# Grouped attention: values stationary, probabilities of two row tiles moving in three products

**Profiler page.** The page is one execution under the profiler, slowest core; times in us unless marked ns, Lnnn a source line. Parts: engine busy times, 40 slices in busy tenths (PEclk is TensorE's granted clock), DMA queues, the critical chain, the costliest instruction groups (busy, mean ns, idle before and its releaser), DMA issues. The chain is left out here.

```text
span 4463.6 us, 58916 instructions
## 1 busy us (share of the span) xinstructions
PE 4129.8 (93%) x23047; PEld 3515.8 (79%) x23047; DVE 2054.2 (46%) x3469; ACT 1966.8 (44%) x3237; POOL 1121.9 (25%) x600
## 2 busy tenths in 40 slices
PE   8989998699959999997999996698999999999998
PEld 6879996567647777876999996697888768888886
DVE  4359773377653333214566568555234224000353
ACT  5248765367664545224555554344323233111232
POOL 0034330000032322112333324210641112122342
PEclk9989998799979999998999997898999999999999
DMA  3744215489863222322111111111653114222342
GB/s 125 255 116 105 48 39 209 182 363 421 370 206 112 86 84 76 98 72 85 44 35 59 35 55 57 57 48 63 228 180 115 66 52 146 66 76 71 130 146 102
DMA packets 299811, 544.95 MB, mean 122 GB/s; under 512 B 81763, under 2 KB 172771, under 8 KB 288483
## 3 DMA queue, kind: packets, MB, share of 16 engines
q1 hardware_dynamic: 281916, 476.13, 31.8%
q10 hardware_dynamic: 10416, 38.80, 2.2%
q0 software_dynamic: 7200, 26.22, 1.5%
HBM read 399.06 MB, written 142.02 MB: 121 GB/s over the span
## 5 line engine op out<-in xcount | busy, mean ns | idle before, releaser
L3482 POOL TENSOR_TENSOR end_w_lo<-end_w_raw,end_w_hi 128x1024 fp32r<-128x1024 f32 x144 | 353.6, 2465 | 835.6 <-ACT end_w_hi L3671 835.5
L3914 PE MATMUL end_ps<-end_xT_hi,end_w_hi 128*128 128x512 f32 (+1 forms) x896 | 344.9, 385 | 4.2 <-DVE end_xT_lo L3511 2.4
L3914 PE MATMUL end_ps<-end_xT_lo,end_w_hi 128*128 128x512 f32 (+1 forms) x896 | 342.9, 383 | 0.0
L3914 PE MATMUL end_ps<-end_xT_hi,end_w_lo 128*128 128x512 f32 (+1 forms) x896 | 342.9, 383 | 0.0
L3671 ACT ACTIVATE end_w_hi<-end_w_raw 128x1024 fp32r<-128x1024 f32 x144 | 149.8, 1054 | 269.1 <-PE end_ps L3914 140.0
L2827 POOL TENSOR_TENSOR mid_w_lo<-mid_w_raw,mid_w_hi 128x1024 fp32r<-128x1024 f32 (+1 forms) x64 | 153.6, 2405 | 406.0 <-ACT mid_w_hi L3015 406.0
L3185 PE MATMUL mid_ps<-mid_w_hi,mid_xT_hi 128*128 128x512 f32 x576 | 229.4, 398 | 1.7 <-DVE mid_xT_lo L2889 1.7
L3185 PE MATMUL mid_ps<-mid_w_hi,mid_xT_lo 128*128 128x512 f32 x576 | 225.0, 391 | 0.0
L3185 PE MATMUL mid_ps<-mid_w_lo,mid_xT_hi 128*128 128x512 f32 x576 | 224.9, 390 | 0.0
L3643 DVE TENSOR_TENSOR end_rows<-end_rows,end_ps 128x512 f32<-128x512 f32 x44 | 30.3, 688 | 417.5 <-PE end_ps L3914 417.5
L3914 PE MATMUL end_ps<-end_w_hi,end_xT_hi 128*128 128x512 f32 x544 | 214.4, 394 | 0.0
(11 more groups left out here) (563 smaller groups left out, 10862.9 us busy)
## 6 DMA issues: line engine op xcount, KB each, us to landing
moe_wgu<-in_w_gate_up SPq DMA_DIRECT2D x34, 2048.0 KB, 11.9
moe_wd<-in_w_down SPq DMA_DIRECT2D x34, 1024.0 KB, 14.3
mid_w_raw<-in_w_in SPq DMA_DIRECT2D x60, 512.0 KB, 4.0
end_w_raw<-in_w_ffn_in SPq DMA_DIRECT2D x88, 256.0 KB, 3.2
end_w_raw<-in_w_ffn_out SPq DMA_DIRECT2D x44, 512.0 KB, 3.6
expert_rows<-moe_out ACTq DMA_DIRECT2D x34, 512.0 KB, 11.2
in_tail<-mid_y SPq DMA_DIRECT2D x56, 256.0 KB, 2.1
qkvT<-mid_conv SPq DMA_DIRECT2D x24, 512.0 KB, 4.4
```

The lines of the kernel that those rows point to most:

```text
L3482: pool.tensor_tensor(halves(w_lo, piece), w_raw[:, 2 * q:2 * q + 2], halves(w_hi, piece).bitcast(F32), ALU.subtract).then_inc(w_split, 1)
L3914: ins = pe.matmul(o_, lhsT, rhs, start=(k == 0 and part == 0), stop=(k == KC - 1 and part == 2))
```

**Starting point.**

| What | Value |
|---|---|
| Median of 3 runs | 4474.97 us (4471.74 to 4479.14) |
| The profiled execution's own time | 4465.42 us |
| Its span in the profile | 4463.6 us |
| TensorE busy, share of the span | 4129.8 us, 93% |
| VectorE busy | 2054.2 us, 46% |
| ScalarE busy | 1966.8 us, 44% |
| GpSimd busy | 1121.9 us, 25% |
| First score of the grouped heads starts | 2837.1 us |
| Last product with the values of the grouped heads starts | 3099.3 us |
| First and last score product of the latent heads start | 461.1 and 679.2 us |

**Computes.**

```python
def _block_attention(q, k, v):
    """Bidirectional GQA swept over 128-query blocks.  q [B,T,KV,G,D], k,v [B,T,KV,D]."""
    ...
    scale = HEAD_DIM ** -0.5

    def one_block(q_blk):
        s = jnp.einsum("bqkgd,btkd->bkgqt", q_blk, k).astype(jnp.float32) * scale
        p = jax.nn.softmax(s, axis=-1).astype(v.dtype)
        return jnp.einsum("bkgqt,btkd->bqkgd", p, v)
    ...
```

**Patch.** The old `attend_heads` goes, `attend_narrow_heads` takes its name and also serves heads whose values are 128 wide (`whole`). For those, v_hi and v_lo fill 128 columns each and three products are added: v_hi with the high and the low probabilities, v_lo with the high ones. The output arrives turned, features on partitions, for 256 queries; ScalarE copies it to SBUF, two transposes bring it back, and VectorE scales four tiles at a time (`GROUP`), as many as one PSUM bank holds. GpSimd splits each set of values. For the narrow heads `GROUP` is eight, as before, and the instructions stay.

```diff
 def attend_heads(nc, name, ident_dram, heads):
...
-    DV = max(job["dv"] for job in heads)
+    DV = heads[0]["dv"]
+    whole = DV == P
+    assert whole or 2 * DV == P
+    assert all(job["dv"] == DV for job in heads)
+    GROUP = BANK // DV
...
-        pT = st.sb("pT", [P, 2, NT, P])
+        pT_hi, pT_lo = (st.sb(n, [P, 2, NT, 2 * P], F32R) for n in ("pT_hi", "pT_lo"))
+        v_both = st.sb("v_both", [P, 2, NT, 2 * DV], F32R)
+        fold = None if whole else st.sb("fold", [P, DV])
+        oT = st.sb("oT", [P, 2, 2 * P])
...
-        o_ps = st.ps("o_ps", [P, 2, BANK])
+        oT_ps = st.ps("oT_ps", [P, BANK])
+        o_ps = st.ps("o_ps", [P, GROUP, DV])
...
-                    for c in range(NT):
-                        ins = pe.matmul(o_ps[:, n % 2, 0:dv], pT[:, n % 2, c], vv[:, s % 2, c, 0:dv], start=(c == 0), stop=(c == NT - 1))
-                    ins.then_inc(summed, 1)
...
                     pe.wait_ge(lo_p, 4 * m + 3 + h)
                     for c in range(h * HALF, (h + 1) * HALF):
-                        for part in (pT_hi, pT_lo):
-                            ins = pe.matmul(oT_ps[:, 0:2 * P], v_both[:, s % 2, c], part[:, m % 2, c],
-                                            start=(c == 0 and part is pT_hi), stop=(c == NT - 1 and part is pT_lo))
+                        v_hi, v_lo = v_both[:, s % 2, c, 0:P], v_both[:, s % 2, c, DV:]
+                        parts = ((v_hi, pT_hi), (v_hi, pT_lo), (v_lo, pT_hi)) if whole else ((v_hi, pT_hi), (v_hi, pT_lo))
+                        for k, (v, part) in enumerate(parts):
+                            ins = pe.matmul(oT_ps[:, 0:2 * P], v, part[:, m % 2, c], start=(c == 0 and k == 0),
+                                            stop=(c == NT - 1 and k == len(parts) - 1))
...
                 def turn_back(m):
-                    j, i = divmod(m, PER)
+                    j, i = divmod(m, GROUP // 2)
                     pe.wait_ge(oT_out, m + 1)
...
                     for u in range(2):
-                        ins = pe.matmul(o_ps[:, 2 * i + u], oT[:, m % 2, u * P:(u + 1) * P], fold[:], start=True, stop=True)
+                        if whole:
+                            ins = turn(pe, o_ps[:, 2 * i + u], oT[:, m % 2, u * P:(u + 1) * P], ident)
+                        else:
+                            ins = pe.matmul(o_ps[:, 2 * i + u], oT[:, m % 2, u * P:(u + 1) * P], fold[:], start=True, stop=True)
                     ins.then_inc(backed, 1)
...
-    attend_narrow_heads(nc, "att", ident, dilated + latent)
+    attend_heads(nc, "att", ident, dilated + latent)
```

More of the change, by code:

```diff
@@ L120, in attend_heads @@
     U = H * NT
[L121 to L128, removed]
-    DV = max(job["dv"] for job in heads)
-    stacked = [2 * job["depth"] == P for job in heads]
-    loads_q = [2 if s else 1 for s in stacked]
-    loads_k = [2 if stacked[j] else 1 for j in first_of]
@@ L133, in attend_heads @@
[L133 to L145, removed]
-        pT = st.sb("pT", [P, 2, NT, P])
[L147 to L150, removed]
-        o_ps = st.ps("o_ps", [P, 2, BANK])
[L153 to L239, removed]
-                    for c in range(NT):
[L241 to L253, removed]
-                        ins = pe.matmul(o_ps[:, n % 2, 0:dv], pT[:, n % 2, c], vv[:, s % 2, c, 0:dv], start=(c == 0), stop=(c == NT - 1))
-                    ins.then_inc(summed, 1)
[L257 to L268, removed]
-                for n in range(U + 2):
-                    if n >= 2:
-                        m = n - 2
-                        act.wait_ge(turned, m + 1)
-                        if m >= 2:
-                            act.wait_ge(summed, m - 1)
-                        act.activation(pT[:, m % 2, 0:HALF], pT_ps[:, 0:HALF], ACT.Copy).then_inc(pT_act, 1)
-                    if n < U:
-                        job = heads[n // NT]
-                        act.wait_ge(topped, n + 1)
-                        if n >= 2:
-                            act.wait_ge(turned, n - 1)
-                        src = s_ps[:, n % 2] if job["bias"] is None else biased[:, n % 2]
-                        act.activation(p[:, n % 2], src, ACT.Exp, bias=neg_top[:, n % 4:n % 4 + 1], scale=job["scale"],
-                                       accum_out=total[:, n % 4:n % 4 + 1]).then_inc(exped, 1)
-            @block.vector
-            def _(dve):
-                ch = Chain(dve, dve_steps)
-                for n in range(U + 3):
-                    if n < U:
-                        j, t = divmod(n, NT)
-                        dve.wait_ge(scored, n + 1)
-                        if n >= 4:
-                            dve.wait_ge(exped, n - 3)
-                        here = slice(n % 4, n % 4 + 1)
-                        if heads[j]["bias"] is not None:
-                            if t == 0:
-                                dve.wait_ge(table_in[j % 2], 16 * bias_count(j))
-                            if n >= 2:
-                                dve.wait_ge(exped, n - 1)
-                            dve.memset(pad[:], 0.0)
-                            at = T - P - t * P
-                            ch.link(dve.tensor_tensor_reduce(biased[:, n % 2], s_ps[:, n % 2], table[:, j % 2, at:at + T],
-                                                             1.0, -3e38, ALU.add, ALU.max, top[:, here]))
-                        else:
-                            ch.link(dve.tensor_reduce(top[:, here], s_ps[:, n % 2], AX.X, ALU.max))
-                        dve.tensor_scalar(neg_top[:, here], top[:, here], -heads[j]["scale"], None, ALU.mult).then_inc(topped, 1)
-                    if 2 <= n < U + 2:
-                        m = n - 2
-                        dve.wait_ge(turned, m + 1)
-                        if m >= 2:
-                            dve.wait_ge(summed, m - 1)
-                        dve.tensor_copy(pT[:, m % 2, HALF:], pT_ps[:, HALF:]).then_inc(pT_dve, 1)
-                    if n >= 3:
-                        m = n - 3
-                        j, t = divmod(m, NT)
-                        dv = heads[j]["dv"]
-                        here = slice(m % 4, m % 4 + 1)
-                        dve.wait_ge(exped, m + 1)
-                        dve.reciprocal(inverse[:, here], total[:, here]).then_inc(inverted, 1)
-                        dve.wait_ge(inverted, m + 1)
-                        dve.wait_ge(summed, m + 1)
-                        if t == 0 and j >= 2:
-                            dve.wait_ge(o_stored[j % 2], 16 * (j // 2))
-                        dve.tensor_scalar(o[:, j % 2, t, 0:dv], o_ps[:, m % 2, 0:dv], inverse[:, here], None, ALU.mult).then_inc(o_out, 1)
-            @block.gpsimd
-            def _(pool):
-                def split_queries(j):
-                    d, u = heads[j]["depth"], j % 2
-                    rows = P if stacked[j] else d
-                    pool.wait_ge(q_in[u], q_total(j))
-                    if j >= 2:
-                        pool.wait_ge(scored, NT * (j - 1))
-                    pool.tensor_tensor(q_hi[0:rows, u], qT[0:rows, u], one[0:rows].to_broadcast([rows, T]), ALU.mult).then_inc(hi_q, 1)
-                    pool.wait_ge(hi_q, j + 1)
-                    if stacked[j]:
-                        pool.tensor_tensor(q_hi[d:P, u], qT[d:P, u], q_hi[d:P, u].bitcast(F32), ALU.subtract).then_inc(split_q, 1)
-                        pool.wait_ge(split_q, j + 1)
-                    else:
-                        pool.tensor_tensor(q_lo[0:d, u], qT[0:d, u], q_hi[0:d, u].bitcast(F32), ALU.subtract).then_inc(split_q, 1)
-                def split_keys(s):
-                    j = first_of[s]
-                    rows, w = P if stacked[j] else heads[j]["depth"], s % 2
-                    pool.wait_ge(k_in[w], k_total(s))
-                    if s >= 2:
-                        pool.wait_ge(scored, NT * (last_of[s - 2] + 1))
-                    pool.tensor_tensor(k_hi[0:rows, w], kT[0:rows, w], one[0:rows].to_broadcast([rows, T]), ALU.mult).then_inc(hi_k, 1)
-                    pool.wait_ge(hi_k, s + 1)
-                    pool.tensor_tensor(k_lo[0:rows, w], kT[0:rows, w], k_hi[0:rows, w].bitcast(F32), ALU.subtract).then_inc(split_k, 1)
-                pool.memset(one[:], 1.0).then_inc(one_set, 1)
-                pool.wait_ge(one_set, 1)
-                for j in range(H):
-                    split_queries(j)
-                    if first_of[KV[j]] == j:
-                        split_keys(KV[j])
@@ L360, in attend_narrow_heads @@
-def attend_narrow_heads(nc, name, ident_dram, heads):
-    NT = T // P
-    H = len(heads)
-    U = H * NT
     HALF, PAIRS, PER = NT // 2, U // 2, NT // 2
@@ L372, in attend_narrow_heads @@
     biased_jobs = [j for j in range(H) if heads[j]["bias"] is not None]
-    DV = P // 2
+    DV = heads[0]["dv"]
+    whole = DV == P
+    assert whole or 2 * DV == P
     assert all(job["dv"] == DV for job in heads)
+    GROUP = BANK // DV
     stacked = [2 * job["depth"] == P for job in heads]
@@ L392, in attend_narrow_heads @@
```

(32 more changed lines are left out.)

**After the run.** Run time stayed within half a per cent, down by 0.3%.

The changed kernel takes 4457.67 us (median of 12 runs, 4452.47 to 4470.36) beside 4474.25 us for the kernel before (12 runs). The ratio is 0.997, with a 95% interval of 0.996 to 0.9979, so it is faster by 0.2 to 0.4%; 0.3% of 4474 us is 13.4 us. The two medians alone are 16.6 us apart, a ratio of 0.9963, which lies inside that interval too.

What follows compares the result with a forecast made beforehand. TensorE was taken to bound the grouped attention: 64 tiles at 3.90 instead of 4.05 us save 9.6 us, plus 1.5 at the start, less 2 at the end, so 9 us less, 4466 us, range 4459 to 4474.

Steps and rivals of the forecast that it cites:

- TensorE sets the pace: Grouped attention, 64 row tiles: TensorE never stands over a tile's 4.05 us, and still sets the pace after the change.
- The price of a pair: Grouped attention, two row tiles: the narrow heads' 6.89 us plus 0.96 for eight passes, less 0.05, makes 7.80 us.
- The turning back: Bringing the grouped heads' turned output back, once a pair: four passes shrink to two, perhaps 0.05 us less.
- The edges: Grouped stage: perhaps 1.5 us more saved at its start, 2 us given back at its end.
- The sum: Grouped stage: 64 tiles times 0.15 us is 9.6 us saved; with start and end, 9 us less, 4466 us.
- The strongest way to a slower kernel: Grouped attention: TensorE stands for one PSUM copy, 0.37 us, every tile: 24 us, 4490 us; slower was given 0.06.

**Why the prediction held in kind, and which of its terms was off.**

The main cause of the measured outcome is that TensorE, which sets the pace, does the product of probabilities and values in less time: a row tile takes 3.80 us instead of 4.05. Before, sixteen float32 passes of 128 columns took 1.70 us a tile; now twelve passes of 256 columns in fp32r, the type of the high and low parts, take 1.51 us, the output's turning back included 1.58. That is 0.12 of the 0.25 us. The rest is won where the product meets its neighbours: with the transposes ahead of it, the product went from 2.57 to 2.30 us, and the score behind it takes 1.37 us instead of 1.48 in every second tile. With one float32 product in place of the three, in the new order, the kernel took 4477.33 us, 1.0012 times the kernel before (0.9996 to 1.0027): the whole gain rests on the three fp32r products. They pay only with two tiles a pass: cut into passes of one tile, the same products made the kernel take 4542.21 us, 1.4% more than before.

Point by point:

- TensorE sets the pace, before and after: right. It was busy for 100 of 100 us in the middle of the stage in both kernels. Without the third product (low values with high probabilities), a pair of tiles went from 7.60 to 6.65 us and the kernel to 4426.05 us, so nothing else held it at 7.60.
- The price of a pair was taken from the narrow heads, which already ran this form with two products, with eight more passes at 0.12 us, 0.96 us in all: right. The third product is worth 7.60 - 6.65 = 0.95 us. That list also held what is won at the product's borders, which the prediction did not name: from the product's passes and the turning back alone, 64 tiles times 0.12 us would have made 7.7 us of steady saving.
- The turning back, put at 0.05 us less a pair than in the narrow heads: the term that was mis-sized. Two transposes hold TensorE for 0.14 us, where the four float32 passes of the narrow heads hold it for 0.36, so 0.22 us go. The row gave the four passes' cost, and halving it would have been closer. With a float32 product in place of the transposes the pair took 7.83 us and the stage 7.5 us more than with them. This is 0.17 of the 0.20 us by which the prediction's 7.80 us a pair missed the 7.60, and so most of why it had 9.6 us of savings over 64 tiles instead of 64 x 0.25 = 16.0.
- The edges: 1.5 us won at the start and 2 us given back at the end were expected. Up to the last row maximum 16.5 us were saved, so the start gave about 0.5; why not more stays open. The drain behind it is 2.6 us longer. The prediction gave as the reason the third product's passes in the last half weighings: without that product the drain is 11.0 us instead of 12.9, so they are 1.9 of the 2.6. Net the edges lost 2.1 us instead of 0.5.
- The sum: the stage is 13.9 us shorter where 9 us were expected, of which the turning back explains 32 x 0.17 = 5.4 us more and the edges 1.6 us less; the 1 us left is 0.03 us a pair, about the roundings of the rows. The two misses went against each other, so the sum is nearer than its terms. The median, 4457.67 us, lies 8 us below the forecast of 4466 us and just under the lower end of the range, 4459; by the ratio, 0.997 times the 4474.97 us of before is 4461.5 us, inside it. The 13.4 us of the ratio are 1.5 times the forecast saving. The kernel is faster by over 0.2%, to which the prediction gave 0.48. The forecast 9 us are 0.2% and lie right at that bound, as the prediction said; that the outcome lies beyond it comes from the turning back, which it had mis-sized.
- The strongest way to a slower kernel, a wait for one copy in every tile: it did not come. TensorE waited twice for the copy of the turned output, 0.5 us each, in the whole stage, and never for the copies of the probabilities.

The Trainium skill, "FP8 and Floating Point Precision", section "TensorE Precision Notes", says that a true FP32 product makes four passes through the array. The trace is near that in time: a float32 product of 128 columns took 1.70 / 8 = 0.213 us, 1.66 ns a column, an fp32r pass of 256 columns 0.119 us, 0.46 ns a column, 3.6 times less. Beside an fp32r pass of 128 columns, 0.112 us, it is 1.9 times. The trace records such a product as two passes of 0.107 us, not four.

**What to carry to other kernels.**

Where TensorE sets the pace, price a change of precision in passes and at the borders to other passes: three fp32r products took 1.51 us where one float32 product took 1.70, but only with 256 columns in each pass, since 128 columns cost nearly the same, and about as much again was won at the borders. Look for the same form already running in another stage of the kernel: it holds both, and the narrow heads gave the new pair to 0.2 us. What was off are the terms that were guessed beside it, the turning back and the edges. When one profile's span contradicts the ratio, compare the stage's own length, from its first to its last instruction, before looking for a cause.

**What the runs showed of the hardware.**

- An fp32r pass of 128 columns came 0.112 us after the one before, of 256 columns 0.119 us. The Trainium skill, "TensorE: Matmul & The Clock Gate", section "LDWEIGHTS (loading the stationary operand)", gives the time of loading a stationary operand as the number of its columns divided by 1.2, in ns. For 128 stationary columns that makes 107 ns, an estimate; the 0.112 us would fit a pace set by these loads, but no run here tells loads and passes apart.
- A score's first pass took 0.32 us to the next one's start when it followed the turning back, and 0.23 us when it followed fp32r passes; likewise the first fp32r pass behind the eight transposes took 0.20 instead of 0.12. The transposes themselves took 0.79 us up to an fp32r pass and 0.87 up to a float32 one. So what a step costs here depends on the kind of its neighbours; read transposes and product together.
- The stage between the narrow attention and the experts has the same instructions in all six profiles. It ran at granted clocks from 1.00 to 0.91 and took from 114 to 124 us by its first and last products. This spread of 10 us is nearly as large as the effect of the change.
